# The input projection's low weight parts on GpSimd, all taps on VectorE, and another order in the final layer norm

**Profile.** The page is one execution under the profiler, slowest core; times in us unless marked ns, Lnnn a source line. Parts: engine busy times, 40 slices in busy tenths (PEclk is TensorE's granted clock), DMA queues, the critical chain, the costliest instruction groups (busy, mean ns, idle before and its releaser), DMA issues. The chain is left out here.

```text
span 3072.2 us, 44569 instructions
## 1 busy us (share of the span) xinstructions
PE 2901.2 (94%) x16510; PEld 2388.6 (78%) x16510; DVE 2149.2 (70%) x3537; ACT 1363.7 (44%) x1943; POOL 630.1 (21%) x500
## 2 busy tenths in 40 slices
PE   8999899999999999999999899699999999999997
PEld 7997688999998888888888786576666666666763
DVE  6998856993985888888888756765455654556642
ACT  4544724343983333333333335454434544454442
POOL 0000304454002322222222100111111212122110
PEclk9999999999999999999999999799999999999999
DMA  5331124344576999999999604499997999999996
GB/s 147 83 83 42 66 73 134 117 141 150 227 280 256 380 347 347 337 341 344 346 345 339 235 26 146 178 370 413 404 406 274 394 416 401 406 408 408 407 397 259
DMA packets 191684, 835.16 MB, mean 272 GB/s; under 512 B 19686, under 2 KB 101222, under 8 KB 148704
## 3 DMA queue, kind: packets, MB, share of 16 engines
q1 hardware_dynamic: 164736, 681.91, 57.3%
q0 software_dynamic: 26784, 151.02, 13.8%
HBM read 785.68 MB, written 56.10 MB: 274 GB/s over the span
## 5 line engine op out<-in xcount | busy, mean ns | idle before, releaser
L3892 DVE TENSOR_TENSOR moe_w_lo<-all_raw,moe_w_hi 128x2048 fp32r<-128x2048 f32 x116 | 263.0, 2287 | 71.5 <-ACT moe_w_hi L3716 71.3
L1953 POOL DMA_INDIRECT experts_pair<-in_peer_pairs,experts_slot x128 | 146.4, 1144 | 547.4 <-DVE all_h L2137 535.6
L3716 ACT ACTIVATE moe_w_hi<-all_raw 128x2048 fp32r<-128x2048 f32 x116 | 219.6, 1916 | 80.5 <-DMA all_raw<-in_w_moe 67.4
L2033 ACT ACTIVATE experts_wu_hi<-all_wu 128x1024 fp32r<-128x1024 f32 x128 | 135.8, 1061 | 247.0 <-PE experts_Y L1985 238.3
L3559 PE MATMUL moe_GU<-moe_w_hi,moe_x_lo 128*128 128x512 f32 x512 | 201.6, 394 | 0.0
L3558 PE MATMUL moe_GU<-moe_w_lo,moe_x_hi 128*128 128x512 f32 x512 | 201.6, 394 | 0.0
L3557 PE MATMUL moe_GU<-moe_w_hi,moe_x_hi 128*128 128x512 f32 x512 | 201.3, 393 | 0.0
L2111 DVE TENSOR_TENSOR experts_wu_lo<-all_wu,experts_wu_hi 128x1024 fp32r<-128x1024 f32 x128 | 156.8, 1225 | 60.3 <-ACT experts_wu_hi L2033 58.1
L1379 POOL TENSOR_TENSOR score_w_lo<-all_hT,score_w_hi 128x1024 fp32r<-128x1024 f32 x59 | 146.0, 2477 | 256.7 <-DVE all_x_lo L1528 132.6
L1974 PE MATMUL experts_H<-all_x_hi,experts_wd_hi 128*128 128x384 f32 x504 | 169.1, 336 | 2.3 <-DVE experts_wd_lo L2107 2.3
L1976 PE MATMUL experts_H<-all_x_hi,experts_wd_lo 128*128 128x384 f32 x504 | 169.2, 336 | 0.0
(11 more groups left out here) (663 smaller groups left out, 7778.2 us busy)
## 6 DMA issues: line engine op xcount, KB each, us to landing
all_raw<-in_w_moe SPq DMA_DIRECT2D x116, 2048.0 KB, 16.6
all_h<-in_w_moe SPq DMA_DIRECT2D x38, 2048.0 KB, 17.5
all_hT<-in_w_moe SPq DMA_DIRECT2D x38, 2048.0 KB, 17.4
all_wu<-in_peer_pairs SPq DMA_DIRECT2D x64, 1024.0 KB, 8.5
all_hT<-in_peer_wdT SPq DMA_DIRECT2D x122, 512.0 KB, 9.7
peer_gates<-gates_out SPq DMA_DIRECT2D x6, 4096.0 KB, 12.1
experts_gt<-peer_gates SPq DMA_DIRECT2D x32, 768.0 KB, 9.6
all_hT<-in_w_in SPq DMA_DIRECT2D x40, 512.0 KB, 3.9
```

Source lines behind the costliest of these rows:

```text
L3716: act.activation(w_hi[p % RING][:], piece_of(r, p), ACT.Copy).then_inc(w_high, 1)
L3892: dve.tensor_tensor(w_lo[p % RING][:], piece_of(r, p), w_hi[p % RING][:].bitcast(F32), ALU.subtract).then_inc(w_low, 1)
```

**Old kernel.**

| | before |
|---|---|
| median of 3 runs | 3078.74 us (3069.91 to 3080.06) |
| the profiled execution | 3073.96 us, span 3072.2 us |
| TensorE busy | 2901.2 us, 94% |
| VectorE busy | 2149.2 us, 70% |
| ScalarE busy | 1363.7 us, 44% |
| GpSimd busy | 630.1 us, 21% |
| granted TensorE clock, mean | 0.983 |

**Computes.**

```python
u = rmsnorm(h, norm_mix_w)                       # 528 tokens (16 meta tokens ahead)
proj = u @ w_in                                  # 1024 x 5136
z, xbc, dt_raw, conf_in = split(proj)
a, g = split(conf_in)                            # 1024 channels each
h_conf = causal_depthwise_conv(a * sigmoid(g), conf_conv_w, conf_conv_b)   # 31 taps
xbc = silu(causal_depthwise_conv(xbc, ssd_conv_w, ssd_conv_b))             # 4 taps, 2048 channels
...
x = layer_norm(h + ffn, ln2_g, ln2_b)            # the output
```

**Patch.** GpSimd makes the low parts of jobs 1 to 39 of the projection. VectorE does taps 2 to 30 in every round; the 14 diagonal products on TensorE, the load of their matrices and the sum that took them in are gone. In the final layer norm VectorE's order becomes: mean, centre of tile 0, and then for each tile its variance, the scaled result of the tile before, the next tile's mean, the reciprocal, and the next tile's centre.

```diff
             def _(pool):
                 ...
+                def low_part(n):
+                    pool.wait_ge(high, n + 1)
+                    pool.tensor_tensor(w_lo[:, n % RING, :, :], w[n % RING], w_hi[:, n % RING, :, :].bitcast(F32),
+                                       ALU.subtract).then_inc(low, 1)
+
+                pool.sem_inc(low, 1)
+                for n in range(1, RING):
+                    low_part(n)
                 pool.wait_ge(dt_high, 1)
                 pool.tensor_tensor(wdt_lo[:], wdt[:], wdt_hi[:].bitcast(F32), ALU.subtract).then_inc(dt_low, 1)
+                for n in range(RING, JOBS):
+                    low_part(n)
 ...
-                pe.wait_ge(diag_in, 16)
-                pe.wait_ge(g_ready, ROUNDS)
-                pe.wait_ge(*released(JOBS - 4))
-                for k in range(CUT, CK):
-                    mm = pe.matmul(ps[:, 2 * (JOBS % 4), :], diag[:, k - CUT, :], gated[:, LAST % 2, k:k + T],
-                                   start=(k == CUT), stop=(k == CK - 1))
-                mm.then_inc(tail_done, 1)
 ...
-                    seg, end = (SEG, CK) if i < LAST else (LAST_SEG, CUT)
-                    for k in range(2 + part * seg, min(2 + part * seg + seg, end)):
+                    for k in range(2 + part * SEG, min(2 + part * SEG + SEG, CK)):
 ...
-                dve.sem_inc(low, 1)
-                for n in range(1, RING):
-                    low_part(n)
                 dve.wait_ge(consts_in, 96)
                 gate(0)
                 for i in range(ROUNDS):
                     for part in range(ROUND):
                         n = RING + ROUND * i + part
-                        if n < JOBS:
-                            low_part(n)
 ...
                 short_convs(2 * ROUNDS - 2)
-                add_tail()
 ...
+                less_mean(0)
                 dve.wait_ge(gain_in, 32)
+                centre(0)
                 for m in range(M):
-                    centre(m)
+                    variance(m)
                     if m >= 1:
                         scale(m - 1)
+                    if m + 1 < M:
+                        less_mean(m + 1)
+                    invert(m)
+                    if m + 1 < M:
+                        centre(m + 1)
                 scale(M - 1)
```

More of the change, by code:

```diff
@@ L244, in stage_project @@
     LAST = ROUNDS - 1
-    CUT = 17
-    LAST_SEG = (CUT - 2) // ROUND
     DT_JOB, DT_TURN = 6, 10
@@ L256, in stage_project @@
         wdt_lo = s.sb("wdt_lo", [P, KD, HEADS], F32R)
-        diag = c.yT[:, 0:KD, :].rearrange("p k t -> p (k t)")[:, 0:(CK - CUT) * P].rearrange("p (k n) -> p k n", n=P)
         taps = s.sb("taps", [P, KD, CK])
@@ L280, in stage_project @@
         raw_in, raw_tap, silu_out, z_out = (s.sem(n) for n in ("raw_in", "raw_tap", "silu_out", "z_out"))
-        conv_out, conv_tap, diag_in, tail_done = (s.sem(n) for n in ("conv_out", "conv_tap", "diag_in", "tail_done"))
+        conv_out, conv_tap = (s.sem(n) for n in ("conv_out", "conv_tap"))
         zeroed = s.sem("zeroed")
@@ L314, in _ @@
                 sp.dma_start(xbias[:], a["ssd_conv_b"]).then_inc(consts_in, 16)
-                sp.dma_start(diag, a["conf_diag"][:, CUT:CK, :]).then_inc(diag_in, 16)
                 for n in range(RING, JOBS):
@@ L481, in dt_finish @@
                                                       in1=e3[0:n, m, :], op0=ALU.max, op1=ALU.add))
[L483 to L486, removed]
                 def short_convs(x0):
@@ L522, in long_conv @@
                         dve.tensor_tensor(y, y, odd[:], ALU.add).then_inc(conv_end, 1)
[L524 to L528, removed]
                 def gate(i):
@@ L3192, in stage_experts @@
         (zero_ok, last_ok, all_stored, gain_in, last_high, last_low, token_ok, hot_ok, chain, folded,
-         summed, centred, squared, var, root, finished, saved) = (s.sem(n) for n in (
+         summed, centred, gained, squared, var, root, inverted, finished, saved) = (s.sem(n) for n in (
              "zero_ok", "last_ok", "all_stored", "gain_in", "last_high", "last_low", "token_ok", "hot_ok", "chain",
-             "folded", "summed", "centred", "squared", "var", "root", "finished", "saved"))
+             "folded", "summed", "centred", "gained", "squared", "var", "root", "inverted", "finished", "saved"))
         sum_src = tokens(c.sum_rows)
@@ L4045, in _, with less_mean, centre, variance @@
                 step = chained(dve, chain)
-                def centre(m):
+                def less_mean(m):
                     dve.wait_ge(summed, m + 1)
                     dve.tensor_scalar(mean[:, m:m + 1], mean[:, m:m + 1], -1.0 / D, None, ALU.mult).then_inc(centred, 1)
+                def centre(m):
                     dve.wait_ge(centred, m + 1)
-                    step(dve.scalar_tensor_tensor(out=result(m), in0=c.h[:, m, :], scalar=mean[:, m:m + 1], in1=gain,
-                                                  op0=ALU.add, op1=ALU.mult))
-                def scale(m):
+                    dve.scalar_tensor_tensor(out=result(m), in0=c.h[:, m, :], scalar=mean[:, m:m + 1], in1=gain,
+                                             op0=ALU.add, op1=ALU.mult).then_inc(gained, 1)
+                def variance(m):
                     v = rstd[:, m:m + 1]
@@ L4057, in scale, with invert @@
                     dve.tensor_scalar(v, v, 1.0 / D, EPS, ALU.mult, ALU.add).then_inc(var, 1)
+                def invert(m):
+                    v = rstd[:, m:m + 1]
                     dve.wait_ge(root, m + 1)
-                    step(dve.reciprocal(v, v))
+                    dve.reciprocal(v, v).then_inc(inverted, 1)
+                def scale(m):
+                    v = rstd[:, m:m + 1]
+                    dve.wait_ge(gained, m + 1)
+                    dve.wait_ge(inverted, m + 1)
                     dve.scalar_tensor_tensor(out=result(m), in0=result(m), scalar=v, in1=shift, op0=ALU.mult,
@@ L4212, in layout @@
     out["ssd_taps"] = channel_rows(v["ssd_conv_w"][0])
-    diag = np.zeros((P, CK, P), np.float32)
-    diag[np.arange(P), :, np.arange(P)] = out["conf_taps"][:, KD - 1, :]
-    out["conf_diag"] = diag
     out["ssd_D"] = channels(np.repeat(v["ssd_D"][0], 64))
```

**Effect.**

| | before | after |
|---|---|---|
| median of 4 runs | 3077.32 us (3069.91 to 3080.06) | 3101.32 us (3099.76 to 3103.68) |
| the profiled execution | 3073.96 us, span 3072.2 | 3102.77 us, span 3100.8 |
| VectorE busy | 2149.2 us | 2186.2 us |
| GpSimd busy | 630.1 us | 746.6 us |
| granted TensorE clock, mean | 0.983 | 0.976 |

The account below looks back on a forecast made before the run. VectorE was taken to bound the projection stage, standing still during GpSimd's low parts. The stage's +50 less about 8 gave +42, the final norm about -2: net +40 on 3078.7, so 3118 us, range 3096 to 3131.

Parts of the forecast that it names:

- the side: Whole kernel: slower, chance 0.86; faster 0.10, within 0.3% 0.04.
- VectorE sets the pace of the projection stage: Projection stage before the change: TensorE's last job ends at 266 us, VectorE's chain at 279.9, and only then the next stage begins.
- A tap stands still until GpSimd is done, some 2.3 us: Projection taps: each low part made while taps are queued costs VectorE some 2.3 us instead of 1.2.
- The stage grows by 42 us: Projection stage: standing, removed low parts, added taps and dropped sum give +50; overlapping starts and pauses take off about 8: +42.
- 85 us of standing: VectorE in the projection stage: 36 low parts behind the first gate, each stopping it for 2.35 us.
- +50: Projection stage: 85 us of standing, less 44 for low parts taken off VectorE, plus 10 for taps, less 1.
- About -2: Final norm: ScalarE's 1.73 us wait before each root goes; matmuls feeding it limit that to about -2.
- If the taps do not stop for GpSimd, the stage ends about 268 and the kernel takes 3065: Projection taps, strongest way to the other side: scalar_tensor_tensor does not stop for GpSimd as tensor_tensor did; faster had chance 0.10.

**Why the prediction had the side right and the size too large.**

The main cause of the loss is that a low part made on GpSimd stops VectorE's taps, the multiply-adds of the 31-tap convolution. 3118 us was forecast (the terms give 3118.7), +40, and 3101.3 measured, +24.0 (+28.6 between the profiled spans). With each low part replaced by two writes of zeros, which kept GpSimd as long at work (2.34 us) but read nothing, no tap was longer than 0.755 us and the kernel took 3059.0 us. With the real low parts, which read two SBUF tiles, 30 taps took about 2.9 us and it took 3101.3.

The 16 us between forecast and result are the sum of three misses: 5.8 us in the projection stage, 5.6 behind it, and 4.6 by which the medians differ from the profiled runs.

**"VectorE sets the pace of the projection stage": right.** VectorE ended the stage at 279.93 us before and at 316.16 after. With the changed kernel's last 14 taps put back on TensorE it ended at 308.04, 8.1 us earlier; 14 starts at 0.66 us less a sum of 0.7 are worth 8.6, and 0.7 of that went into a wait for TensorE. TensorE did wait for low parts after the change, as the trace has it (us in all, times, longest), but its last job ended 20 us before VectorE:

```profile
PE proj_ps L377 <- POOL all_w_lo L323: 21.2, 5, 6.1
```

**"A tap stands still until GpSimd is done, some 2.3 us": right in kind, 2.14 us.** A stopped tap takes 2.88 us where 0.74 is its own. The forecast took this from a tensor_tensor of VectorE in the next stage; the scalar_tensor_tensor of the taps does the same. The Trainium skill's page "SBUF — State Buffer", section "Who interferes with whom", says that a VectorE instruction with two SBUF inputs contends with a GpSimd instruction that reads SBUF, and not with one that only writes. Both halves agree with the runs: 2.88 us beside the subtraction, 0.755 at most beside the zero writes.

**"The stage grows by 42 us": 36.2 measured.** VectorE's queue from the first gate on, after against before:

| term | us |
|---|---|
| the taps' standing, 132.2 + 104.0 - 232 x 0.74 | +64.5 |
| four small instructions on a 128x80 tile that stood too, 9.3 against 0.8 | +8.4 |
| 14 more taps, a start each 0.66 us | +9.3 |
| more idle time ahead of the taps, 3.0 against 0.4 | +2.6 |
| 36 low parts gone, a start each 1.13 us | -40.7 |
| the last sum gone | -0.7 |
| no more waits for high parts | -7.7 |

That is +35.7; the first gate itself began 0.5 us later. The forecast's 85 us of standing was 73 (64.5 + 8.4): each stop cost about 2.14 us instead of 2.35, and of the 36 low parts one stopped nothing and one a tap for 0.9 us only. The forecast took 8 us off its +50 for overlaps and pauses, a figure without a row. Measured, the terms that it had come to +40.8, and VectorE's idle time fell by 5.1, above all as it no longer waited for high parts.

**"About -2" for the rest of the kernel: the term that failed in kind, as a gain was missing; -7.6 measured.** Behind the stage the profiled runs show three terms.

The first is a loss: the next stage took 2.6 us more. TensorE had stood still for 22 us ahead of it (2.5 before), and its granted clock was 0.76 over the first 10 us there, against 0.94 before; over the first 5 us it was 0.53, near the lower of its two levels (1.2 GHz), against 1.00. The fourteenth product of the stage started 1.7 us further behind; the other 0.9 us is no more than the profiled runs of one stage differ by (1.3 us between the kernel before and the one with the norm's order alone). The windows of before and of after (length; PE, PEld, DVE, ACT, POOL busy; then clock, DMA share, GB/s):

```profile
281.00:291.00 10.00, 9.51 (x50) 6.21 (x50) 6.19 (x12) 6.56 (x17) 0.30 (x1) 0.94 0.62 214
```

```profile
317.60:327.60 10.00, 9.64 (x46) 6.63 (x46) 4.76 (x11) 4.90 (x13) 0.00 (x0) 0.76 0.62 214
```

The second is the norm, which gave 3.3 us instead of 2.

The third is a gain of 7.3 us that the forecast had no term for, between the last product of the mixture of experts and the norm. There TensorE before has two pauses of 2.4 us that end at nothing in the profile, and products at the lower clock behind them (0.50 against 1.00 after). It has them in the three kernels that keep the 14 diagonal products (16510 matmuls by the page): the kernel before, the one with the norm's order alone, and the changed one with the products put back. It has none in the three without them (16482): the changed kernel, the one with the projection's part alone, and the one whose GpSimd writes zeros. So dropping the 14 products cost about 8 us at the front and gave about 7 at the end, 2700 us later.

The traces hold a likely reason. The DMA queue that the profile calls "q8 instruction" moves 16 KB at a time, and these loads fall as follows (us of the span; ahead of the first pause, or of the place where it would be):

| kernel | load begins | last product ends | next product starts |
|---|---|---|---|
| before | 3039.50 | 3039.67 | 3042.11 |
| the norm's order alone | 3048.85 | 3048.89 | 3051.47 |
| the products put back | 3068.15 and 3068.52 | 3068.38 | 3072.60 |
| changed | 3076.70 | 3078.83 | 3079.09 |
| the projection's part alone | 3083.85 | 3086.18 | 3086.39 |
| zero writes on GpSimd | 3030.86 | 3032.90 | 3033.25 |

With a single load the next product starts 2.4 to 2.6 us after that load begins, in every kernel. Without the 14 products the load begins 2.0 to 2.3 us before the last product ends, so most of that time passes while TensorE still works. The second pause has a load of its own at its start, at 3042.71 before. So TensorE seems to wait for instructions there, and a shorter program shifts the loads. No run moved a load alone, and the profile does not say whose instructions these are, so this cause stays open.

In sum, the next stage began 36.8 us later, and the last product of the mixture of experts came another 2.4 us later (2.6 of the next stage, less 0.2 since): 36.8 + 2.4 - 7.3 - 3.3 = +28.6, the difference of the spans. The last 4.6 us to the medians' +24.0 lie within what the runs of one kernel differ by.

**"If the taps do not stop for GpSimd, the stage ends about 268 and the kernel takes 3065": the price was near,** the condition did not hold here. With zero writes on GpSimd in place of the low parts the next stage began at 268.5 us and the kernel took 3059.0, 16.8 us below the runs before beside it, where 3065 stood for 13.7 below. That the total came so near is partly luck: the pauses were gone here too, which the forecast did not have, and in the profiled run the stages from the projection to the mixture of experts took 4.8 us more than before.

**What to carry to other kernels.**

GpSimd is no free helper for a VectorE whose queue is full of instructions with two SBUF operands: price a GpSimd operation that reads SBUF by nearly its whole length in VectorE's queue (here 2.14 us of standing for an operation of 2.4 us), and compare that with what VectorE would take for it (1.13). A stopped neighbour can be read from a trace that has the two engines side by side once, as a long VectorE row whose end follows GpSimd's by less than the row's usual length (0.55 us for 0.74 here). When instructions leave one engine's program, look in the trace for pauses put down to "issue" far behind the change, and for instruction loads at their start, as they may come or go.

**What the runs showed of the hardware that was not expected.**

GpSimd is not always the one that wins. One low part, issued at 113.33, was 13.38 us under way while 16 taps ran back to back at 0.73 us, and it seems to have got through only when VectorE's order came to a small tensor_scalar, which then stood itself; the rows are from the timelines of GpSimd and of VectorE after:

```profile
113.33 13.38 POOL L323 TENSOR_TENSOR all_w_lo<-all_hT,all_w_hi 128x1024 fp32r<-128x1024 f32 x1 [4.61 <-ACT all_w_hi L386]
...
123.78 0.73 DVE L509 SCALAR_TENSOR_TENSOR proj_odd<-proj_gated,proj_taps,proj_odd 128x512 f32<-128x512 f32 x1
124.44 2.33 DVE L469 TENSOR_SCALAR proj_e<-proj_e 128x80 f32<-128x80 f32 x1
```

All other low parts that met taps were at most 0.6 us longer under way than one that met none. Why this one was not, no run here shows. And that tensor_scalar has a single SBUF input and took 0.19 us before: an instruction of VectorE with one input can stand for GpSimd too. The section of the Trainium skill's page "SBUF — State Buffer" cited above counts tensor_scalar among the operations that can take both of VectorE's ports and so contend, and this trace agrees: 2.33 us beside GpSimd, 0.19 alone.

A tensor_scalar also stood beside a GpSimd operation that reads nothing, which no tap did. With zero writes on GpSimd in place of the low parts, two of them took 0.89 and 0.91 us, where they take 0.19 to 0.20 alone, and the first ended 0.06 us after GpSimd's write:

```profile
114.66 1.38 POOL L327 MEMSET proj_idle<- 128x1536 f32 x1 [3.59 <-ACT all_w_hi L390]
115.21 0.89 DVE L473 TENSOR_SCALAR proj_e<-proj_e 128x80 f32<-128x80 f32 x1
```
